# Sliding attention in another order: scores two units ahead, pooling behind the first chunks, one matmul for two heads of a weighted sum

## What was changed

TensorE: the first scores and the first pooling chunk move ahead of the wait for the last rotated q; scores go two units ahead, and stand between the transposes of a unit and its weighted sum; the chunks and pooling products stand behind the weighted sums. VectorE: each pooling difference (widest window first, with the weight's columns in that order) stands behind the first four units; in the last ones the mask and maximum two units ahead stand before the scaling. ScalarE: unit 0 is scaled here too, and exponentials go two units ahead. The pooling differences get tiles of their own. In both attentions one matmul of 256 columns takes two heads of a weighted sum where there were two of 128.

```diff
@@ -220,7 +220,7 @@
             v_tok = in_a("v_tok", [P, NT, P])
             PAD = 16
             win = in_a("win", [P, 2, PAD + S])
-            dif_of = [in_a(f"dif{i}", [P, S])[:, :] for i in range(2)]
+            in_a("dif_pad", [P, 2 * S])
             sc = in_a("sc", [P, 2, 4, 2 * P])
             pT = in_a("pT", [P, 2, 4, P])
             small = in_a("small", [P, 2, 4, 4])
...
@@ -283,6 +283,7 @@
             return slice(C * x, C * x + C)
 
         DIAGONALS = ((0, 0), (1, 1), (0, 1), (1, 0))
+        POOL_GROUPS = (3, 2, 1, 0)
         HALF_BANKS, TURN_BANKS = ((4, 5), (0, 1)), (2, 3)
 
         def two_banks(b, width):
...
@@ -627,25 +628,31 @@
                     if i == 1:
                         last.then_inc(sem("swa_scores"), 1)
 
-            def weigh_window(n, g, unit):
-
-                tiles = [j for j in (n - 1, n) if j >= 0]
+            def window_tiles(n):
+                return [j for j in (n - 1, n) if j >= 0]
+
+            def turn_window(n, g, unit):
+
                 pe.wait_ge(*nth("swa_probs", 4 * (unit + 1)))
                 if unit:
                     pe.wait_ge(*nth("swa_turned_read", unit))
-                for b, j in enumerate(tiles):
+                for b, j in enumerate(window_tiles(n)):
                     for h in range(4):
                         last = nc.tensor.transpose(bank[4 + b][:, h * P:(h + 1) * P],
                                                    sc[:, unit % 2, h, b * P:(b + 1) * P], ident)
                 last.then_inc(sem("swa_turned"), 1)
+
+            def sum_window(n, g, unit):
+
+                tiles = window_tiles(n)
                 pe.wait_ge(*nth("swa_turned_read", unit + 1))
                 if unit:
                     pe.wait_ge(*nth("swa_out_read", unit))
-                for h in range(4):
-                    e, i = h % 2, h // 2
-                    for b, j in enumerate(tiles):
-                        last = nc.tensor.matmul(bank[6][64 * e:64 * e + 64, i * P:(i + 1) * P],
-                                                v_tok[:, j, 64 * g:64 * g + 64], pT[:, b, h, :],
+                for b, j in enumerate(tiles):
+                    for e in range(2):
+                        last = nc.tensor.matmul(bank[6][64 * e:64 * e + 64, 0:2 * P]
+                                                .rearrange("p (i t) -> p i t", i=2),
+                                                v_tok[:, j, 64 * g:64 * g + 64], pT[:, b, e::2, :],
                                                 start=(b == 0), stop=(b == len(tiles) - 1), skip_group_check=True)
                 last.then_inc(sem("swa_out"), 1)
 
...
@@ -705,25 +712,35 @@
                 last = nc.tensor.transpose(bank[6][:, n * P:(n + 1) * P], z[:, 1, n * P:(n + 1) * P], ident)
             last.then_inc(sem("v_turned"), 1)
             rotate_q(3)
-            pe.wait_ge(*nth("w_pool_in", 16))
+            units = [(n, g) for n in range(NT) for g in range(2)]
+
+            def pool_product(i):
+
+                if i == 0:
+                    pe.wait_ge(*nth("w_pool_in", 16))
+                    pe.wait_ge(*nth("z_read", 10))
+                else:
+                    pe.wait_ge(*nth("pooled", i))
+                pe.wait_ge(*nth("pool_diff", i + 1))
+                nc.tensor.matmul(bank[7][:, :], wp[:, POOL_GROUPS[i], :], z[:, 2 + i, :], start=True, stop=True)\
+                    .then_inc(sem("pool_product"), 1)
+
+            pe.wait_ge(*nth("rot_used", 4))
+            attend_window(*units[0], 0)
+            mix_in(6)
             pe.wait_ge(*nth("rot_used", 6))
-            pe.wait_ge(*nth("v_read", 1))
-            units = [(n, g) for n in range(NT) for g in range(2)]
-            attend_window(*units[0], 0)
+            attend_window(*units[1], 1)
             for u, (n, g) in enumerate(units):
-                if u + 1 < len(units):
-                    attend_window(*units[u + 1], u + 1)
-                if u < 4:
-                    mix_in(6 + u)
-                else:
-
-                    pe.wait_ge(*nth("z_read", 10))
-                    pe.wait_ge(*nth("pool_diff", u - 3))
-                    if u > 4:
-                        pe.wait_ge(*nth("pooled", u - 4))
-                    nc.tensor.matmul(bank[7][:, :], wp[:, u - 4, :], dif_of[u % 2], start=True, stop=True)\
-                        .then_inc(sem("pool_product"), 1)
-                weigh_window(n, g, u)
+                turn_window(n, g, u)
+                if u + 2 < len(units):
+                    attend_window(*units[u + 2], u + 2)
+                if u == 0:
+                    pe.wait_ge(*nth("v_read", 1))
+                sum_window(n, g, u)
+                if u < 3:
+                    mix_in(7 + u)
+                elif u < 7:
+                    pool_product(u - 3)
 
             pe.wait_ge(*nth("swa_masked", 4 * len(units)))
             sum_squares("pool", 4, "pool_in_sq", "pool_in_sq_used")
...
@@ -912,15 +929,14 @@
                     v, j = items[x]
                     k = turn[0] + x
                     pe.wait_ge(*nth("p2T_ready", k + 1))
-                    for h in range(4):
-                        e, i = h % 2, h // 2
+                    for e in range(2):
                         if v == 2:
-                            lhs, rhs = vct[0:8 * n + 7, g, :], p2T[0:8 * n + 7, k % 2, h, :]
+                            lhs, rhs = vct[0:8 * n + 7, g, :], p2T[0:8 * n + 7, k % 2, e::2, :]
                         else:
-                            lhs, rhs = v2_tok[:, v, j, 64 * g:64 * g + 64], p2T[:, k % 2, h, :]
-
-                        last = nc.tensor.matmul(dst[64 * e:64 * e + 64, i * P:(i + 1) * P], lhs, rhs,
-                                                start=(x == 0 and i == 0), stop=(v == 2), skip_group_check=True)
+                            lhs, rhs = v2_tok[:, v, j, 64 * g:64 * g + 64], p2T[:, k % 2, e::2, :]
+
+                        last = nc.tensor.matmul(dst[64 * e:64 * e + 64, :].rearrange("p (i t) -> p i t", i=2), lhs, rhs,
+                                                start=(x == 0), stop=(v == 2), skip_group_check=True)
                     last.then_inc(sem("p2T_used"), 1)
                     return last
 
...
@@ -1364,26 +1380,28 @@
                                      bank[6][:, 0:2 * P].rearrange("p (i t) -> p i t", i=2), ACT.Copy)\
                     .then_inc(sem("swa_out_read"), 1)
 
-            def pool_squares(k0):
-                for k in range(k0, k0 + 2):
-                    act.wait_ge(*nth("pooled", k + 1))
-                    if k >= 2:
-                        act.wait_ge(*nth("pool_in_sq_used", k - 1))
-                    nc.scalar.activation(sq[:, k % 2, :], mixed[:, k, :], ACT.Square).then_inc(sem("pool_in_sq"), 1)
+            def pool_square(i):
+                act.wait_ge(*nth("pooled", i + 1))
+                if i >= 2:
+                    act.wait_ge(*nth("pool_in_sq_used", i - 1))
+                nc.scalar.activation(sq[:, i % 2, :], mixed[:, POOL_GROUPS[i], :], ACT.Square)\
+                    .then_inc(sem("pool_in_sq"), 1)
 
             exps(*units[0], 0)
+            scale_probs(*units[0], 0)
+            exps(*units[1], 1)
             for u, (n, g) in enumerate(units):
-                if u < 4:
-                    exps(*units[u + 1], u + 1)
                 copies(n, g, u)
-                if 4 <= u < len(units) - 1:
-                    exps(*units[u + 1], u + 1)
-                if u == len(units) - 1:
-                    pool_squares(0)
-                store_out(n, g, u)
                 if u < 4:
                     scale_probs(*units[u + 1], u + 1)
-            pool_squares(2)
+                if u == len(units) - 1:
+                    pool_square(0)
+                    pool_square(1)
+                store_out(n, g, u)
+                if u + 2 < len(units):
+                    exps(*units[u + 2], u + 2)
+            pool_square(2)
+            pool_square(3)
 
             act.wait_ge(*nth("swa_out_read", len(units)))
             for k in range(4):
...
@@ -1844,12 +1862,10 @@
                 dve.wait_ge(*nth("w_used", FIRST["w_in"] + 7 + g))
                 nc.vector.tensor_tensor(z[:, 6 + g, :], bank[7][:, :], rstd[:, :], ALU.mult).then_inc(sem("z_read"), 1)
 
-            def pool_difference(g):
-
-                dve.wait_ge(*nth("z_read", 7 + g))
-                if g >= 2:
-                    dve.wait_ge(*nth("pool_product", g - 1))
-                dif, u = dif_of[g % 2], z[:, 6 + g, :]
+            def pool_difference(i):
+
+                dve.wait_ge(*nth("z_read", 7 + i))
+                g, dif, u = POOL_GROUPS[i], z[:, 2 + i, :], z[:, 6 + i, :]
                 pool_link(nc.vector.tensor_copy(win[:, 0, PAD:], u))
                 src = 0
                 for j in range(g + 1):
...
@@ -1901,23 +1918,29 @@
                 dve.wait_ge(*nth("swa_step", 2 * unit + 1))
                 nc.vector.reciprocal(sm[:, 3, :], sm[:, 3, :]).then_inc(sem("swa_step"), 1)
```

(33 more changed lines are left out.)

## The program it belongs to

```python
z = h @ w_in                       # pooling input u (4 groups of 128), q (8 heads of 64), k, v (2 kv heads)
# pooling: windows 2, 4, 8, 16 for the four groups
mean = (csg[:, 1:] - csg[:, start]) / cnt[None, :, None]
outs.append(mean - uf[:, :, lo:hi])
y = jnp.einsum('bsgc,gcd->bsgd', d, w_pool).reshape(B, S, POOL_WIDTH) * pool_scale
# sliding attention: blocks of 128 queries see their own block and the one before
s = jnp.where(valid, einsum(q, k) * HEAD_DIM ** -0.5, NEG_INF)
p = jax.nn.softmax(jnp.concatenate([s, sink], axis=-1), axis=-1)[..., :-1]
o = jnp.einsum('bnkgqj,bnjkd->bnqkgd', p, vb)
...
y = jnp.concatenate([rms_norm(pool_out, g_pool), rms_norm(attn_out, g_attn)], axis=-1) @ w_out
# second block, each of the three branches: probabilities times values, then gated and summed
o = gt[..., 0:1] * o_cmp + gt[..., 1:2] * o_slc + gt[..., 2:3] * o_win
```

## Where the time went without the edit

| | |
|---|---|
| time, median of 3 runs | 1942.52 us (1942.04 to 1943.04) |
| profiled execution | 1942.0 us, its span 1940.1 us |
| TensorE matmul busy | 1843.9 us (95%), 11700 instructions |
| TensorE weight load busy | 1463.9 us (75%) |
| VectorE busy | 774.7 us (40%) |
| ScalarE busy | 436.0 us (22%) |
| GpSimd busy | 1269.6 us (65%) |
| chain that ended last | PE 89%, DVE 7%, ACT 2%, issue 1% |

### One profiled run, no edit

One profiled execution on the slowest core, in us unless ns is written; L12 is line 12 of the kernel. 1 busy time (PEld: TensorE's weight loads), 2 busy tenths in 40 slices (PEclk: granted clock), 3 DMA queues, 4 the chain that ended last, 5 costly groups with the idle time before them and its releaser, 6 DMA issues.

```text
span 1940.1 us, 29759 instructions
## 1 busy us (share of the span) xinstructions
PE 1843.9 (95%) x11700; PEld 1463.9 (75%) x11700; DVE 774.7 (40%) x1348; ACT 436.0 (22%) x885; POOL 1269.6 (65%) x621
## 2 busy tenths in 40 slices
PE   7999999988779999999899999998889999999998
PEld 5888888856557888888577787667776878888887
DVE  4333361164654333311322434515755445555301
ACT  3000001033522000000212245644534122112000
POOL 6888888844075888888566643242465867777773
PEclk8999999989989999999899999999999999999999
DMA  4222333221021222233332352140014322222331
GB/s 156 94 93 96 103 91 98 83 92 66 12 87 59 94 96 97 93 99 96 137 131 76 121 180 70 55 153 34 4 42 196 98 87 96 93 95 92 101 92 60
DMA packets 58779, 180.32 MB, mean 93 GB/s; under 512 B 6931, under 2 KB 13843, under 8 KB 58172
## 3 DMA queue, kind: packets, MB, share of 16 engines
q1 hardware_dynamic: 49132, 165.83, 25.4%
q10 hardware_dynamic: 9552, 13.13, 2.0%
HBM read 165.81 MB, written 13.13 MB: 92 GB/s over the span
## 4 chain that ended last, share of the span: by engine, by line
PE 89%; DVE 7%; ACT 2%; issue 1%; DMA 0%; SPq 0%; DVEq 0%; ACTq 0%
PE bank L546 26%; PE bank L547 25%; PE bank L548 25%; PE bank L596 1%; PE bank L893 1%; PE bank L922 1%; PE bank L866 1%; DVE h_lo L1714 1%; PE bank L828 1%; DVE xT L1761 1%; DVE tmp L1758 1%; PE bank L1081 1%; PE bank L1053 0%; PE bank L647 0%; DMA prm<-params_dram 0%
## 5 line engine op out<-in xcount | busy, mean ns | idle before, releaser
L454 POOL TENSOR_TENSOR w_hi<-w_raw,one 128x1024 fp32r<-128x1024 f32 (+1 forms) x279 | 524.5, 1880 | 537.9 <-PE bank L548 527.5
L456 POOL TENSOR_TENSOR w_lo<-w_raw,w_hi 128x1024 fp32r<-128x1024 f32 (+1 forms) x279 | 691.8, 2480 | 21.9
L546 PE MATMUL bank<-h_hi,w_hi 128*128 128x512 f32 x1528 | 621.1, 406 | 26.8 <-DVE h_lo L1714 12.1
L547 PE MATMUL bank<-h_lo,w_hi 128*128 128x512 f32 x1528 | 598.9, 392 | 0.0
L548 PE MATMUL bank<-h_hi,w_lo 128*128 128x512 f32 x1528 | 598.3, 392 | 0.0
L546 PEld LDWEIGHTS bank<-h_hi,w_hi 128*128 128x128 f32 x1528 | 289.2, 189 | 109.8 <-issue 28.3
L547 PEld LDWEIGHTS bank<-h_lo,w_hi 128*128 128x128 f32 x1528 | 289.5, 189 | 68.0 <-issue 10.7
L548 PEld LDWEIGHTS bank<-h_hi,w_lo 128*128 128x128 f32 x1528 | 289.1, 189 | 61.2
L546 PE MATMUL bank<-a_hi,w_hi 128*128 128x512 f32 x528 | 205.4, 389 | 0.0
L547 PE MATMUL bank<-a_lo,w_hi 128*128 128x512 f32 x528 | 205.4, 389 | 0.0
L548 PE MATMUL bank<-a_hi,w_lo 128*128 128x512 f32 x528 | 205.4, 389 | 0.0
(11 more groups left out here) (347 smaller groups left out, 1944.9 us busy)
## 6 DMA issues: line engine op xcount, KB each, us to landing
w_raw<-w_ffn_gu_dram SPq DMA_DIRECT2D x88, 512.0 KB, 3.4
w_raw<-w_conv_up_dram SPq DMA_DIRECT2D x44, 512.0 KB, 3.5
w_raw<-w_ffn_down_dram SPq DMA_DIRECT2D x32, 448.0 KB, 3.2
w_raw<-w_ffn_down_dram SPq DMA_DIRECT2D x16, 512.0 KB, 3.5
w_raw<-w_out_dram SPq DMA_DIRECT2D x16, 512.0 KB, 3.5
w_raw<-w_gates_dram SPq DMA_DIRECT2D x16, 512.0 KB, 3.5
w_raw<-w_rwkv_dram SPq DMA_DIRECT2D x14, 512.0 KB, 3.5
w_raw<-w_conv_down_dram SPq DMA_DIRECT2D x16, 448.0 KB, 3.3
```

The source lines that it names most:

```text
L454: nc.gpsimd.tensor_tensor(w_hi[:, s, 0:width], raw, one[:, 0:1].to_broadcast([P, width]), ALU.mult).then_inc(sem("w_rounded"), 1)
L456: nc.gpsimd.tensor_tensor(w_lo[:, s, 0:width], raw, w_hi[:, s, 0:width].bitcast(F32), ALU.subtract).then_inc(sem("w_split"), 1)
L546: nc.tensor.matmul(dst, hi, rhs_hi[:, k, :], start=start and k == k0, stop=False)
L547: nc.tensor.matmul(dst, hi, rhs_lo[:, k, :], start=False, stop=False)
```

## A guess before measuring

TensorE was taken to set the time, often waiting for others in the sliding attention. 11 us there and 3 us in the other attention, 14 in all, gave 1928.5 us, range 1922.5 to 1934.5.

## On the chip

Change in run time: -0.39%.

The changed kernel takes 1935.13 us (median of 10 runs, 1929.91 to 1937.66) against 1942.66 us before (10 runs, 1939.51 to 1944.70). The ratio is 0.9961 with a 95% interval of 0.9952 to 0.9970: faster by about 7.5 us. In a second series beside it the ratio was 0.9958 (0.9945 to 0.9972), 1932.41 us against 1941.50.

What follows compares the result with a forecast made beforehand.

Steps and rivals of the forecast that it cites:

- 3 us from the merged weighted sums: Other attention: four records of 256 columns take about 0.53 us against 0.59 us an item, 3 us over 48 items.
- 11 us from the order: Sliding attention stage: the sum of the gains forecast at the second chunk, in units 1 to 3 and in the last units.
- 3.4 were forecast: Sliding attention, up to the second chunk: a projection chunk fills the 2.99 us gap before the first scores; 3.4 us gained.
- forecast at 1.3 and 0.9 us: First sliding unit: scaled weights come about 1.3 us after TensorE asks, its copy, behind the second unit's exponentials, about 0.9 us.
- 2.4 were forecast: Sliding attention, units 1 to 3: the scores cover ScalarE's copy of the turned weights; about 2.4 us more gained.
- the forecast's 5 us: Last sliding units: the pooling with most additions is out of the way, waits of 0.9 to 1.4 us remain; 5 us gained.
- about 20 us in place of 30: Sliding attention, from the last chunk to the final weighted sum: about 20 us counted where 30 stood.
- 1.5 us for a slow clock: Last sliding units: about 1.5 us taken off the gain for a clock that may still fall.
- The way in which it would have become slower: Both attentions: 256-column sums of two heads stop overlapping, costing 23 us and about 7 us against 11 saved; 1961 us; slower 0.03.

## Afterwards

### Why the prediction was right in the order and wrong in the size

The main cause of the measured outcome is the order of work in the sliding attention. With the new order alone, and the weighted sums as they were, the kernel took 1931.85 us, 0.9952 of the kernel before; with the merged sums alone it took 1943.38 us, 1.0013 of it. The stage of the sliding attention, from the first matmul on the keys to the first of w_out, went from 101.8 us to 91.5 and 93.2 us in two traces of the changed kernel.

- **The step that failed: 3 us from the merged weighted sums.** The forecast took the weighted sum of one item of the other attention (four heads, one key tile), as four records of 256 columns, to need 0.53 us in place of 0.59 us for eight of 128. The 0.53 us were half of the 1.06 us that eight score records of 256 columns take. The four records need 0.58 us, and the merge alone gave no gain. In the trace of before the single records of an item start in pairs 6 to 7 ns apart; the program gives the heads to the two halves of the array's columns in turn, so a pair is read as one record for each half. The first two pairs start 0.16 us apart and the next ones 0.11 us; after, there are two pairs, 0.27 us apart. The two halves already worked side by side, and each still takes 512 columns an item, as before. The scores' pace misled because their group has four pairs, over which the fixed part at the edges of a group is spread; an item has two. In the Trainium skill, "TensorE: Matmul & The Clock Gate", section "Part 3: Packing small matmuls — row/col tiling", matmuls at different tile positions run at the same time, starting about 4 ns apart; this trace agrees on the overlap, with starts 6 to 7 ns apart.
- **11 us from the order** was near: 10.3 us in the first trace of the changed kernel, which is its fastest run, and 8.6 us in the second, where the clock stood at 0.88 for a stretch. By parts, in the first trace, where a unit is one of the eight pairs of query block and kv head and a chunk one of the four pooling projections between them: up to the second chunk the gain was 2.4 us where 3.4 were forecast (460.67 against 462.80 us, with a start that was 0.3 us later). The new waits there were forecast at 1.3 and 0.9 us and measured at 0.74 and 1.30, and a third of 0.37 us for VectorE was not foreseen. Units 1 to 3 gave 1.9 us where 2.4 were forecast; the copies are hidden there, as forecast. From the last chunk to the final squares 24.1 us stood where 30.0 did, a gain of 5.9 us. That the forecast's 5 us came near is luck: it counted about 20 us in place of 30 and took off 1.5 us for a slow clock, which makes 8.5 us and not 5. The count was 4 us too low, although the waits left there, five of 1.13 to 1.34 us, were of the size forecast; the slow clock did not come in this trace.
- **What the gap and the pooling are worth.** With the first scores and the chunk behind them waiting again for the last rotated q, and all else as changed, the kernel took 1937.87 us, 5.5 us more than the changed one in the same series (3.9 to 4.5 us by the ratios): a wait of 2.94 us came back, and a clock of 0.84 over the 22 us around it. With the pooling's running sums put back behind the later units it lost 4 to 5 us (ratio 0.9984 against 0.9958 to 0.9961), and the part from the last chunk to the final squares took 31.2 us in place of 24.1. Both are parts of the order, and each brings back part of the slow clock, so a wait here costs more than its own length. The scores two units ahead, which hide the copies, were not put back by themselves; their 1.9 us are read from the trace.
- **The range failed** by 0.6 us: its upper end was 1934.5 us. Without the 3 us of the merged sums the same forecast would have read 1931.5 us; with the order alone the kernel took 1931.85. For the changed kernel that is inside the spread of the measured runs (1929.9 to 1937.7 us), and 3.6 us under its median of 1935.13. This rest was not split by a run. A cost of the merge of 1 to 2 us is possible (ratio 1.0013 with it alone). The program behind the stage took 1416.8 to 1420.9 us in traces of kernels that do not differ there. Of the changed kernel's first ten runs the two with a mean clock of 0.986 took 1929.9 and 1930.5 us, the four with 0.980 or 0.981 1935.2 to 1937.7 us, though one with 0.985 took 1936.0. Which stages hold the extra time of a median run is open.
- **The way in which it would have become slower**, merged sums of the two halves that no longer overlap and take 1.06 us an item, did not happen: the records still start in pairs, and an item takes 0.58 us.

### What to carry to other kernels

When the engine that sets the time stands still, move independent work of its own into that place, and look at what then comes late behind it: here a wait of 2.99 us and the slow clock behind it went, new waits of 2.4 us in all came, and 2.4 us were gained. In a chain over three engines the length of the list ahead of the short operation that is waited for counts more than that operation: taking a few additions of VectorE out of the last units was worth 4 to 5 us. Before merging matmuls, look whether their records already start side by side; here they did, the number of columns stayed the same, and merging saved nothing.

### What the runs showed of the hardware

Behind TensorE's stall of 2.9 to 3.0 us the granted clock fell to its lower level (1.2 GHz of 2.4) in the trace of before and in the one with that stall put back. Behind waits of 0.74, 1.30 and 0.37 us it fell in one execution of the changed kernel (0.88 over 14 us) and not in another (1.00). With the same waits it kept 1.00 in the kernel with the new order and unmerged weighted sums, and fell to 0.88 in the one with the pooling late, so one trace does not tell the cost of such waits.

The same holds far from the change. Busy time by stretch before, around the first projections that are held back to fill the second block's attention:

```profile
1045.00:1065.00 20.00, 19.26 (x69) 12.65 (x68) 10.74 (x16) 2.91 (x5) 8.85 (x5) 0.91 0.16 53
```

The same work after:

```profile
1035.00:1055.00 20.00, 19.27 (x77) 13.07 (x76) 11.62 (x17) 3.74 (x6) 10.45 (x6) 1.00 0.16 52
```

About 1.7 us of the 12.2 us between these two traces were gained there, in code that did not change: the gain stood at 10.1 us ahead of it (chain of waits, 1043.94 against 1033.85 us) and at 11.75 us behind it (1095.34 against 1083.59).

A small addition of VectorE, 128x4 with both inputs in SBUF, took 0.16 us in all eight units before and up to 1.28 us after. Timeline of VectorE after:

```profile
467.44 1.13 DVE L1917 TENSOR_TENSOR small<-small 128x4 f32<-128x4 f32 x1
...
475.34 1.13 DVE L1917 TENSOR_TENSOR small<-small 128x4 f32<-128x4 f32 x1
```

Timeline of GpSimd after:

```profile
466.49 2.06 POOL L455 TENSOR_TENSOR w_hi<-w_raw,one 128x1024 fp32r<-128x1024 f32 x1 [6.83 <-PE bank L549]
...
474.25 2.21 POOL L455 TENSOR_TENSOR w_hi<-w_raw,one 128x1024 fp32r<-128x1024 f32 x1 [3.20 <-PE bank L549]
```

Each addition ends within 0.03 us of GpSimd's pass over a weight chunk (468.57 and 468.55; 476.47 and 476.46 us), and so do the two other long ones: it had waited for it. None of the eight started inside such a pass before. In the Trainium skill, "SBUF — State Buffer", section "SBUF: two separate sides", the two engines share a pair of ports, which is locked for a whole instruction when VectorE has two inputs in SBUF and GpSimd reads SBUF; the rows agree. The new order put the additions beside those passes. An earlier one (0.62 us, at 459.06) lies just ahead of the 0.37 us for which TensorE waited; behind the others, up to 490 us, TensorE had no wait of more than 0.11 us.
